# Down projection of a SwiGLU block: 512-column chunks with weights in four pieces, in place of 256-column chunks

### What does this kernel compute?

```python
# mixing sub-layer (attention, gating, memory): left out
x = layer_norm(DEEPNORM_ALPHA * x + mix, ln1_g, ln1_b)
f = (silu(x @ w_gate) * (x @ w_up)) @ w_down      # w_down: 5632 x 2048
x = layer_norm(DEEPNORM_ALPHA * x + f, ln2_g, ln2_b)
```

### What was edited?

The weights of the down projection are laid out in 4 chunks of 512 columns. A chunk's weights come in four pieces of 11 contraction blocks, each with a buffer and a DMA of its own (1408 KB as bf16). In chunks 0 to 2 the eight token tiles accumulate at the same time in eight PSUM banks: for each piece, all eight tiles take 11 matmuls, and then that piece of the next chunk is loaded into its place. The last chunk goes tile by tile, all four pieces for one tile. The residual for it comes tile by tile into three rotating buffers (`Y3`). LayerNorm's gain and bias are loaded earlier into places of their own, and the normalisation goes in pieces of 1024, 512 and 512 columns.

```diff
-    d_wd = din("wd", [8, 128, NF * 256])
+    d_wd = din("wd", [4, 128, NF * 512])
...
-        wdb = [A("wdA", [128, NF, 256], BF16, 128 * K), A("wdB", [128, NF, 256], BF16, 150 * K)]
...
+        wdp = [A(f"wdp{p}", [128, 11, 512], BF16, (128 + 11 * p) * K) for p in range(4)]
+        Y01 = A("Y01", [128, 2, 8, 512], F32, 64 * K)
+        Y2 = A("Y2", [128, 8, 512], F32, 172 * K)
+        Y3 = [A(f"Y3_{i}", [128, 512], F32, (196 + 2 * i) * K) for i in range(3)]
...
-        def load_wd(c):
-            S.dma("pool", [cast_dma(wdb[c % 2][:, 11 * i:11 * i + 11, :],
-                                    d_wd.ap()[c].rearrange("p (k c) -> p k c", c=256)[:, 11 * i:11 * i + 11, :]) for i in range(4)],
-                  f"s_wd{c % 2}", writes=[f"wd{c % 2}"])
+        wd_v = d_wd.ap().rearrange("c p (k n) -> c p k n", n=512)
+
+        def load_wd(c, p):
+            S.dma("pool", cast_dma(wdp[p][:, :, :], wd_v[c][:, 11 * p:11 * p + 11, :]), f"s_wd{p}", writes=[f"wd{p}"])
...
+        def load_Y3(t):
+            S.dma("sp", plain_dma(Y3[t % 3][:, :], d_x1.ap()[t * 128:(t + 1) * 128, 1536:2048]), f"s_y3_{t % 3}",
+                  reads=[f"x1d{t}"], writes=[f"Y3_{t % 3}"])
...
-            if f_ in (8, 16):
-                load_wd(f_ // 8 - 1)
+            if f_ in (8, 12, 16, 20):
+                load_wd(0, f_ // 4 - 2)
...
+            pieces = [(Y01[:, :, t, :], 0, 2, [f"Y0_{t}", f"Y1_{t}"]),
+                      (Y2[:, t:t + 1, :], 1024, 1, [f"Y2_{t}"]),
+                      (Y3[t % 3][:, :].unsqueeze(1), 1536, 1, [f"Y3_{t % 3}"])]
...
-        for c in range(8):
...
-            for t in range(8):
...
-                run_all([Group(acc_mms(lambda k, t=t: hT_ap(k, slice(t * 128, (t + 1) * 128)), lambda k, c=c: wdb[c % 2][:, k, :], NF),
-                               [f"hT{f_}_{t // 4}" for f_ in range(NF)] + [f"wd{c % 2}"], evac, 256)])
-                if c == 7:
-                    ln2_A(t)
-                    if t >= 1:
-                        ln2_B(t - 1)
-            if c + 2 < 8:
-                load_wd(c + 2)
+        def down_group(c, t):
+            def evac(ps, bn):
+                ap, nm = Yt(c, t), yn(c, t)
+                S.op("dve", lambda e: e.scalar_tensor_tensor(out=ap, in0=ap, scalar=ALPHA, in1=ps, op0=ALU.mult, op1=ALU.add),
+                     reads=[bn, nm], writes=[nm])
+                S.op("dve", lambda e: e.bn_stats(out=stats_d[:, t, c, :], in_=ap), reads=[nm], writes=[f"st2_{t}"])
+            return Group(acc_mms(lambda k: hT_ap(k, slice(t * 128, (t + 1) * 128)), lambda k: wdp[k // 11][:, k % 11, :], NF),
+                         [], evac)
+
+        def down_part(g, t, p):
+            g.rd = [f"wd{p}"] + [f"hT{f_}_{t // 4}" for f_ in range(NF)]
+            run_mms(g, 11)
+
+        for c in range(3):
+            gs = [down_group(c, t) for t in range(8)]
+            for p in range(4):
+                for t in range(8):
+                    down_part(gs[t], t, p)
+                load_wd(c + 1, p)
+        for t in range(8):
+            g = down_group(3, t)
+            for p in range(4):
+                down_part(g, t, p)
+            ln2_A(t)
+            if t >= 1:
+                ln2_B(t - 1)
         ln2_B(7)
```

More of the change, by code:

```diff
@@ L259, in build_program @@
         sgt = [A("sgt0", [128, 512], F32, 196 * K), A("sgt1", [128, 512], F32, 198 * K)]
-        wdb = [A("wdA", [128, NF, 256], BF16, 128 * K), A("wdB", [128, NF, 256], BF16, 150 * K)]
[L261 to L267, removed]
+        wdp = [A(f"wdp{p}", [128, 11, 512], BF16, (128 + 11 * p) * K) for p in range(4)]
+        Y01 = A("Y01", [128, 2, 8, 512], F32, 64 * K)
+        Y2 = A("Y2", [128, 8, 512], F32, 172 * K)
+        Y3 = [A(f"Y3_{i}", [128, 512], F32, (196 + 2 * i) * K) for i in range(3)]
+        ln2g = A("ln2g", [128, 2048], F32, 188 * K)
+        ln2b = A("ln2b", [128, 2048], F32, 120 * K)
+        stats_d = A("stats_d", [128, 8, 4, 6], F32, 202 * K)
+        mv_d = A("mv_d", [128, 8, 4], F32, 203 * K)
         psf = [st.enter_context(nc.psum_tensor(f"psf{i}", [128, 512], F32)) for i in range(8)]
@@ L1024, in gu_unit, with Yt, yn @@
             run_all([gu_])
-        def load_wd(c):
-            S.dma("pool", [cast_dma(wdb[c % 2][:, 11 * i:11 * i + 11, :],
-                                    d_wd.ap()[c].rearrange("p (k c) -> p k c", c=256)[:, 11 * i:11 * i + 11, :]) for i in range(4)],
-                  f"s_wd{c % 2}", writes=[f"wd{c % 2}"])
+        wd_v = d_wd.ap().rearrange("c p (k n) -> c p k n", n=512)
+        def load_wd(c, p):
+            S.dma("pool", cast_dma(wdp[p][:, :, :], wd_v[c][:, 11 * p:11 * p + 11, :]), f"s_wd{p}", writes=[f"wd{p}"])
         X1D = [f"x1d{t}" for t in range(8)]
         x1_v = d_x1.ap().rearrange("(t p) c -> p t c", p=128)
-        def Yt(c):
-            return Y0[:, :, :] if c == 0 else Y1[:, c - 1, :, :] if c < 5 else Y5[:, c - 5, :, :]
+        def Yt(c, t):
+            return Y01[:, c, t, :] if c < 2 else Y2[:, t, :] if c == 2 else Y3[t % 3][:, :]
+        def yn(c, t):
+            return f"Y{c}_{t}" if c < 3 else f"Y3_{t % 3}"
         def load_Y(c):
-            S.dma("sp", plain_dma(Yt(c), x1_v[:, :, c * 256:(c + 1) * 256]), f"s_y{c}", reads=X1D, writes=[f"Y{c}_{t}" for t in range(8)])
+            out = Y01[:, c, :, :] if c < 2 else Y2[:, :, :]
+            S.dma("sp", plain_dma(out, x1_v[:, :, c * 512:(c + 1) * 512]), f"s_y{c}", reads=X1D, writes=[f"Y{c}_{t}" for t in range(8)])
+        def load_Y3(t):
+            S.dma("sp", plain_dma(Y3[t % 3][:, :], d_x1.ap()[t * 128:(t + 1) * 128, 1536:2048]), f"s_y3_{t % 3}",
+                  reads=[f"x1d{t}"], writes=[f"Y3_{t % 3}"])
         gu_unit(0, 0)
@@ L1047, in build_program @@
         load_gu(4)
-        S.alias([f"xc0_{t}" for t in range(8)] + ["xr0", "xr1", "xr0b", "xr1b", "ln_b", "xb0", "xb1"], ["wd0", "wd1"])
-        S.alias(OCX, [f"Y0_{t}" for t in range(8)])
-        load_Y(0)
+        S.alias([f"xc0_{t}" for t in range(8)] + ["xr0", "xr1", "xr0b", "xr1b", "ln_b", "xb0", "xb1"], [f"wd{p}" for p in range(4)])
+        S.alias(OCX, ["ln_b2"])
+        S.dma("sp", plain_dma(ln2b[:, :], bcast_rows(d_ln2b, 2048)), "s_c5", writes=["ln_b2"])
         for f_ in range(2, NF):
@@ L1055, in build_program @@
                 load_gu(f_ + 3)
-            if f_ in (8, 16):
-                load_wd(f_ // 8 - 1)
[L1060 to L1063, removed]
+            if f_ in (8, 12, 16, 20):
+                load_wd(0, f_ // 4 - 2)
+        S.alias([f"x1T_{t}" for t in range(8)], [f"Y{c}_{t}" for c in range(2) for t in range(8)])
+        S.alias(["gu0", "gu1", "gu2"], [f"Y2_{t}" for t in range(8)] + ["ln_g2"])
+        S.alias(["sgt0", "sgt1", "ln_g"], [f"Y3_{i}" for i in range(3)])
+        S.alias(["sgt0", "sgt1", "ln_g"] + [f"lnst{t}" for t in range(8)] + [f"lnmv{t}" for t in range(8)],
+                [f"st2_{t}" for t in range(8)] + [f"mv2_{t}" for t in range(8)])
+        for c in range(3):
             load_Y(c)
+        S.dma("sp", plain_dma(ln2g[:, :], bcast_rows(d_ln2g, 2048)), "s_c4", writes=["ln_g2"])
+        for t in range(3):
+            load_Y3(t)
         def ln2_A(t):
@@ L1075, in ln2_B @@
             recip(mv, mn)
[L1076 to L1084, removed]
-                      reads=names, is_output=True)
@@ L1087, in build_program @@
-        for c in range(8):
-            if c == 7:
-                S.alias(["wd0"], ["ln_g", "ln_b"])
-                S.dma("sp", [plain_dma(ln2g[:, :], bcast_rows(d_ln2g, 2048)), plain_dma(ln2b[:, :], bcast_rows(d_ln2b, 2048))],
-                      "s_c4", writes=["ln_g", "ln_b"])
-            for t in range(8):
[L1093 to L1097, removed]
-                run_all([Group(acc_mms(lambda k, t=t: hT_ap(k, slice(t * 128, (t + 1) * 128)), lambda k, c=c: wdb[c % 2][:, k, :], NF),
-                               [f"hT{f_}_{t // 4}" for f_ in range(NF)] + [f"wd{c % 2}"], evac, 256)])
-                if c == 7:
-                    ln2_A(t)
-                    if t >= 1:
-                        ln2_B(t - 1)
-            if c + 2 < 8:
-                load_wd(c + 2)
+            pieces = [(Y01[:, :, t, :], 0, 2, [f"Y0_{t}", f"Y1_{t}"]),
+                      (Y2[:, t:t + 1, :], 1024, 1, [f"Y2_{t}"]),
+                      (Y3[t % 3][:, :].unsqueeze(1), 1536, 1, [f"Y3_{t % 3}"])]
@@ new lines, in ln2_B @@
+            for ap, lo, n, names in pieces:
+                cs = slice(lo, lo + 512 * n)
+                g_ap = ln2g[:, cs].rearrange("p (c d) -> p c d", d=512)
+                b_ap = ln2b[:, cs].rearrange("p (c d) -> p c d", d=512)
+                S.op("dve", lambda e, ap=ap, g_ap=g_ap: e.scalar_tensor_tensor(out=ap, in0=ap, scalar=mv[:, 0:1], in1=g_ap,
+                                                                             op0=ALU.subtract, op1=ALU.mult),
+                     reads=names + [mn, "ln_g2"], writes=names)
+                S.op("dve", lambda e, ap=ap, b_ap=b_ap: e.scalar_tensor_tensor(out=ap, in0=ap, scalar=mv[:, 2:3], in1=b_ap,
```

(10 more changed lines are left out.)

### Where does the old version spend its time?

How to read it: one execution, slowest core, us unless ns; L and a number is a source line. 1 busy time by engine, 2 the same in 40 slices (tenths; PEclk the granted TensorE clock), 3 DMA queues, 4 the chain that set the end, 5 groups by cost and what they waited for, 6 DMA issues and landing times.

```text
span 1781.3 us, 27064 instructions; the slowest of 8 cores (1749.3 to 1781.3 us)
## 1 busy us (share of the span) xinstructions
PE 1654.3 (93%) x10774; PEld 1018.6 (57%) x10774; DVE 498.6 (28%) x820; ACT 270.5 (15%) x467; POOL 95.1 (5%) x135
## 2 busy tenths in 40 slices
PE   6899999999999953998999999999999999999992
PEld 2578887555555531444444444444444478888882
DVE  0053110046555532787101010010101011111148
ACT  0210001144444410234000000000000000000000
POOL 2100000000000000000001001000000000100000
PEclk9878889999999975999999999999999999999996
DMA  9995859323443296544447749544445354456624
GB/s 149 161 171 95 139 85 123 87 46 65 83 91 75 50 188 106 122 157 158 73 78 106 119 71 137 83 82 71 71 79 84 51 166 66 66 81 87 91 100 142
DMA packets 154977, 180.59 MB, mean 101 GB/s; under 512 B 54591, under 2 KB 105279, under 8 KB 154344
## 3 DMA queue, kind: packets, MB, share of 16 engines
q0 software_dynamic: 63152, 114.30, 41.6%
q1 hardware_dynamic: 88620, 59.85, 12.4%
q10 hardware_dynamic: 3084, 4.72, 1.9%
HBM read 270.03 MB, written 27.82 MB: 167 GB/s over the span
## 4 chain that ended last, share of the span: by engine, by line
PE 81%; DVE 7%; DMA 7%; issue 2%; POOL 1%; ACT 1%; SPq 1%; DVEq 0%; ACTq 0%; POOLq 0%
PE psf L335 75%; DMA ring<-winsg 3%; DMA woc<-wout 2%; DMA trilf<-tril 1%; DVE Y L346 1%; PE psf L843 1%; DVE Y L351 1%; DVE xr L935 1%; DVE xr L346 1%; DMA xc<-xo 1%; DVE stats_c L937 1%; PE psf L671 1%; PE psf L670 1%; SPq L291 1%; DVE xr L351 0%
## 5 line engine op out<-in xcount | busy, mean ns | idle before, releaser
L335 PE MATMUL psf<-x1T,gu 128*128 128x512 bf16 x2816 | 610.0, 380 | 0.0
L335 PEld LDWEIGHTS psf<-x1T,gu 128*128 128x128 bf16 x2816 | 276.0, 98 | 333.2 <-issue 2.5
L1016 DVE TENSOR_TENSOR hTa<-psf,sgt 128x512 bf16<-128x512 f32 x64 | 44.3, 692 | 394.6 <-PE psf L335 391.5
L335 PE MATMUL psf<-xTo,ring 128*128 128x512 bf16 x640 | 152.8, 379 | 0.0
L1013 ACT ACTIVATE sgt<-psf 128x512 f32<-128x512 f32 x88 | 52.6, 598 | 544.2 <-PE psf L335 544.2
L335 PE MATMUL psf<-xTh,ring 128*128 128x512 bf16 x512 | 126.9, 379 | 0.0
L335 PE MATMUL psf<-ring,xTh 128*128 128x256 bf16 x1024 | 123.8, 289 | 0.0
L335 PE MATMUL psf<-wdA,hTa 128*128 128x256 bf16 x1024 | 117.0, 273 | 0.0
L335 PE MATMUL psf<-wdB,hTa 128*128 128x256 bf16 x1024 | 117.0, 273 | 0.0
L335 PEld LDWEIGHTS psf<-ring,xTh 128*128 128x128 bf16 x1024 | 105.7, 103 | 17.5
L335 PE MATMUL psf<-ring,xTo 128*128 128x256 bf16 x768 | 103.5, 307 | 5.8 <-DMA ring<-winsg 2.9
(11 more groups left out here) (144 smaller groups left out, 1344.9 us busy)
## 6 DMA issues: line engine op xcount, KB each, us to landing
gu<-wgu POOLq DMA_DIRECT2D x44, 1024.0 KB, 9.5
wdA<-wd POOLq DMA_DIRECT2D x16, 704.0 KB, 16.9
wdB<-wd POOLq DMA_DIRECT2D x16, 704.0 KB, 17.0
xTh<-xTh POOLq DMA_DIRECT2D x8, 1024.0 KB, 40.3
ring<-winqk POOLq DMA_DIRECT2D x8, 1024.0 KB, 12.8
woc<-wout POOLq DMA_DIRECT2D x8, 1024.0 KB, 19.8
Y<-x1d SPq DMA_DIRECT2D x8, 1024.0 KB, 13.4
vd<-vst SPq DMA_DIRECT2D x96, 64.0 KB, 8.2
```

What stands on the lines that cost most here:

```text
L335: return [(lambda e, ps, k=k: e.matmul(ps, lhsT=lhs(k), rhs=rhs(k), start=(k == 0), stop=(k == n - 1))) for k in range(n)]
L1016: S.op("dve", lambda e: e.tensor_tensor(out=hT_ap(f_, slice(tb * 512, (tb + 1) * 512)), in0=ps, in1=sgt[tb][:, :], op=ALU.mult), reads=[bn ...
```

### How long did it take before?

| | us |
|---|---|
| time, median of 3 runs | 1760.68 (1760.31 to 1762.61) |
| the profiled execution, span of its slowest core | 1781.3 |
| spans of the 8 cores in it | 1749.3 to 1781.3 |
| TensorE busy in it | 1654.3 (93%) |
| VectorE busy in it | 498.6 (28%) |

### What was expected?

TensorE was taken to bound the stage until the last chunk, where VectorE takes over. Matmuls 301, tail 17 and wait 7.5 give 325.5 against 341 us, about 15 less: 1746 us, 8 times in 10 within 1739 to 1753.

### Did it help?

Faster: a run takes 0.7% less time than it did.

The changed kernel takes 0.993 of the time before (95% interval 0.991 to 0.995): 1747.9 and 1749.6 us against a median of 1761.05 us, about 12 us less. Four of the changed kernel's six runs, in which one die ran at a lower granted clock (1774.7 to 1951.5 us), are left out of these numbers. The span of the profiled execution is 1746.2 us.

What follows compares the result with a forecast made beforehand.

Steps and rivals of the forecast that it cites:

- VectorE's backlog gone, shorter tail: Last chunk of the down projection: 512 columns leave no VectorE backlog; 17 us behind the last matmul in place of 33.
- 512-column matmuls: Down projection on TensorE: 1408 matmuls of 512 columns take 301 us against 308 for 2816 of 256, 7 us less.
- wait for the last weight piece, with its slow matmuls: Start of chunk 3: TensorE stalls 6 to 8 us once for the last weight piece; 7.5 us in the sum.
- a lower clock behind the wait: TensorE after the stall in chunk 3: perhaps some us at a lower clock.
- The way to the other side: Every chunk's start: pieces reload slower than some 57 us, each chunk stalls 8 us or more; about 1765 us.

### Why was the prediction right?

The main cause: before the change, VectorE could not keep up in the last chunk of the down projection and ended 33 us behind the last matmul; the change makes the last chunk's tiles twice as wide, so they come slowly enough, and the end lies 17 us behind the last matmul. That is 16.4 us gained, and all else together costs 1.7 to 2.8 us: the matmuls give 3.7 us, and a new wait for weights takes 5.3 to 6.5.

The stage is counted here on each core from VectorE's last multiplication of the gate stage to the end; TensorE's part of it ends with the start of the last matmul, and the rest is the tail.

| us, stage of the down projection | forecast | measured |
|---|---|---|
| VectorE's backlog gone, shorter tail | -16 | -16.4 |
| 512-column matmuls | -7 | -3.7 |
| wait for the last weight piece, with its slow matmuls | +7.5 | +5.3 to +6.5 |
| stage (before: forecast from 341, measured 340.3) | 325.5 | 325.5 to 326.7 |

That the sum comes out within about 1 us is in part luck: the gain from the matmuls was put 3.3 us too high and the cost of the wait 1 to 2 us too high, and the two errors work against each other. The largest term, the tail, was right by itself.

- **The backlog: right, in mechanism and size.** The prediction held that VectorE needs 7.5 us for a tile of the last chunk and TensorE 4.8, and that with 9.4 us on TensorE against about 8 the backlog would go. After the change a tile comes every 9.5 us, and VectorE works 8.04 us on it and waits 1.46 us for TensorE. With the normalising passes of six tiles left out, the kernel before took 0.9905 of its time and its tail shrank from 33 to 16.5 us, although 32.5 us of VectorE work were gone; the same cut in the changed kernel left 0.9932 and a tail of 17 us, no change. VectorE's backlog from the earlier tiles set the end before the change and no longer does after it; the about 16.4 us from the last evacuation to the end stay in both.
- **The matmuls: the term that was mis-sized.** The prediction took 214 ns for a 512-column matmul, by dividing 40 us by the 187 counted in them, and so put TensorE's part at 301 us against 308 read from the trace before: 7 us. A count in a stretch includes those that only reach into it, which weighs more the longer each of them lasts. From one activation of the gate stage to the next, in the kernel before, lie 32 matmuls of 512 columns:

```profile
1396.24 0.60 ACT L1013 ACTIVATE sgt<-psf 128x512 f32<-128x512 f32 x1 [6.31 <-PE psf L335]
1403.15 0.60 ACT L1013 ACTIVATE sgt<-psf 128x512 f32<-128x512 f32 x1 [6.31 <-PE psf L335]
```

  That is 6.91 us / 32 = 215.9 ns. With it 1408 matmuls take 304.0 us, and without the last load TensorE's part was 303.3 to 303.4 us on every core, against 307.0 before: 3.7 us (the 301 was 2.3 us too low, the 308 1 us too high). Put back to 256 columns, with all else as changed, 22 matmuls took 2.40 us, 109.1 ns each, and TensorE's part was 307.1 to 307.2 us beside the wait on the three cores where the clock stayed full. The Trainium skill, "TensorE: Matmul & The Clock Gate", section "Back-to-back issue gap", gives N / 2.4 + 2.5 ns at full clock as the gap of what it calls an isolated matmul of N columns, an estimate of 215.8 ns for 512 and 109.2 ns for 256 columns. The trace agrees with both (215.9 and 109.1 ns), in an unbroken stream; it does not show the about 131 ns that the same section states as sustained for 512 columns, and the measurement decides.
- **The wait: right in mechanism, a little too long.** The load that is issued when chunk 2 ends was put at 13 to 15 us, from loads of half the size that ran four at a time; alone it landed in 9.8 to 11.4 us, and TensorE waited 3.4 to 4.9 us where 6 to 8 were forecast. The prediction also named a lower clock behind the wait: the granted clock fell to 0.83 to 0.89 on the mean of 10 us there, so part of the matmuls ran at the lower level (1.2 in place of 2.4 GHz), which cost another 1.6 to 1.9 us (TensorE's part, less the wait and the 303.3 us that it takes without that load). With that load left out, wait and slow matmuls were both gone and the stage was 5.4 to 6.4 us shorter. The Trainium skill, "DMA: Bandwidth & Descriptors", section "Anatomy of one DMA", fits 2.0 us plus the bytes at 436 GB/s; if the 2.88 MB that are read in f32 count, this is an estimate of 8.6 us. The trace shows 9.8 at the least, and the measurement decides.
- **The way to the other side did not come.** The prediction named one way to no gain, about 1765 us: each piece reloaded too slowly, so that every chunk begins with a stall. On the slowest core the slowest load took 20.2 us against some 57 us that three passes over the tiles give, and TensorE waited for weights once.
- **What stays open.** The stage is 13.6 to 14.8 us shorter and the time 12 us, with an interval of 9 to 16, so the difference is within the noise. The change also moves loads in the gate stage, but that stage lasts 600 to 601 us from its first to its last multiplication in both kernels. When it begins varies by 12 us from core to core in one execution (806.9 to 818.9 us in the changed kernel), and no run here shows why.

### What carries over to other kernels?

Before widening matmuls for TensorE's sake, look at what follows the last one: if the last chunk's producer is faster per tile (4.8 us) than the engine that finishes the tiles (7.5 us), the difference is lost at the end for each tile that queues up (here 6 x 2.75 = 16.5 us), and a slower, wider last chunk gives it back. A chunk that turns from passes over all tiles to tile by tile wants all its weights at once, so its last piece must be issued a whole load ahead of its use (here 7 us of work stood against a load of 10 to 11). Take rates from the distance between like events, not from counts in a stretch.

### What did the runs show of the hardware?

Equal waits did not have equal results for TensorE's clock. In the changed kernel, a wait of 3.5 us (core 0) was followed by matmuls at the lower clock, 0.84 granted on the mean of the 10 us around it; with 256-column matmuls, after a wait of 3.54 us on core 0, the granted clock stayed at 1.00:

```profile
1640.00:1650.00 10.00, 6.51 (x24) 2.51 (x22) 0.00 (x0) 0.00 (x0) 0.00 (x0) 0.84 0.60 107
```

```profile
1660.64 2.56 PE L1114 MATMUL psf<-wdp,hTb 128*128 128x256 bf16 x22 [3.54 <-DMA wdp<-wd]
```

```profile
1660.00:1670.00 10.00, 9.36 (x86) 8.43 (x87) 1.80 (x4) 1.49 (x2) 0.00 (x0) 1.00 0.01 2
```

The first line is the changed kernel's core 0, the other two are the 256-column kernel's. On the core of the latter that waited 6.4 us the clock fell, to 0.68 on the mean of 10 us, and on one that waited 3.75 us to 0.83. What decides between the two results no run here shows.
